# Two recurrence jobs share one stretch of exponentials and roots in the turn of a hybrid diffusion backbone; gMLP inputs ahead of the gates, last scans in the second Fourier stage

### What does this kernel compute?

```python
for l in range(2):
    h = ffn_sublayer(h, ...); hc = ffn_sublayer(hc, ...)
    xa, ga, u, v, f = split(rmsnorm_adaln(h) @ w_in)      # 512, 512, 256, 256, 256 columns
    y_lru = lru_branch(xa, ...)                            # both directions, added
    y_a = y_lru * gelu(ga)
    y_b = gelu(u) * (W_s gelu(v) + b)                      # chunks of 128 tokens
    y_c = real(fft2(f))                                    # over 4096 tokens and 64 channels
    h = h + gate * (concat(y_a, y_b, y_c) @ w_out)
    h = ffn_sublayer(h, ...)
def rglru_direction(xc, ...):                              # xc: width-4 convolution of xa
    r, i = sigmoid(gates[0]), sigmoid(gates[1])
    a = exp(-8 * r * softplus(-lam))
    b = sqrt(1 - a * a) * i * xc
    h[t] = a[t] * h[t-1] + b[t]                            # a scan, forward or reversed
```

### What was edited?

In the turn of both layers:

- Job 0 and 1 (`cc < 2`) compute the square of `a` on VectorE (a new step `decay_sq`) instead of ScalarE.
- Decays of both jobs and then roots of both jobs stand together in one lambda of `part_b`, without a unit between; their `fin` steps follow in the third run, and the gates of job 1 go to the second run. `y` of both, and all of jobs 2 and 3 up to the last root, are in `part_c`.
- `fin` and `y` of job 3 go behind the first unit of the second Fourier stage.
- First run: `f`, `v` and two of the four `u` units of the block before. Second run: `f` of the last block, the two other `u` units, `ga0` and `ga1` of the block before, with `gp` from 0.4 to 0.95. Third run: `u`, `v`, `ga0`, `ga1` of the last block.

```diff
--- before.py
+++ after.py
@@ -1067,9 +1067,13 @@
         def decay():
             for part in parts:
                 d, tok, n, rows, col, first = part
-                s = P.step("decay_exp", (("decay", "decay", 2),), l=l, cc=cc, d=d, n=n, rows=rows, col=col, tanh=job["tanh"],
-                           s_free=home_free(rows[2]))
+                split_sq = mode == "turn" and cc < 2
+                s = P.step("decay_exp", (("decay", "decay", 1 if split_sq else 2),), l=l, cc=cc, d=d, n=n, rows=rows, col=col,
+                           tanh=job["tanh"], s_free=home_free(rows[2]), dve=split_sq)
                 job["decay", d, tok] = s["decay"]
+                if split_sq:
+                    s = P.step("decay_sq", ("decay_sq",), n=n, rows=rows, col=col, decay=s["decay"], s_free=home_free(rows[2]))
+                    job["decay", d, tok] = s["decay_sq"]
             for part in parts:
                 d, tok, n, rows, col, first = part
                 s = P.step("lru_in", ("lru_in",), src=job["src"], n=n, row=rows[1], col=col, c0=tok - xtok, xc=job["xc"],
@@ -1637,7 +1641,7 @@
         ny, nx = n1, n2
         rest5 = mix_rest(lsb, l, n1, here=True)
         nsteps = norm_steps(lsb, lslot, l, 1, n1, "mix")
-        run(rest["f"] + rest["ga0"] + rest["u"], [(0.1, nsteps[0])], spread(nsteps[1:], 0.15, 0.6))
+        run(rest["f"] + rest["v"] + rest["u"][:2], [(0.1, nsteps[0])], spread(nsteps[1:], 0.2, 0.8))
 
         (tokA, mA, _), = conv_range(lsb, desc, False, True)
         (offA, nA, _, _), = [g for g in lsb["segs"] if g[3] == 0]
@@ -1663,20 +1667,25 @@
         xas[3]()
         J = jobs
         g0, g1, g2, g3 = [j["gates"] for j in jobs]
-        part_a = [g0[0], convs[2], J[2]["cast"], *g0[1:], convs[3], J[0]["decay"]]
-        part_b = [*g1, J[0]["root"], J[0]["fin"], J[3]["cast"], J[1]["decay"]]
-        part_c = [J[0]["y"], *g2, J[1]["root"], J[1]["fin"], J[1]["y"], J[2]["decay"]]
-        part_c += [*g3, J[2]["root"], J[2]["fin"], J[2]["y"], J[3]["decay"], J[3]["root"], J[3]["fin"], J[3]["y"]]
+        part_a = [*g0, convs[2], J[2]["cast"], *g1, convs[3]]
+        both = [J[0]["decay"], J[1]["decay"], J[0]["root"], J[1]["root"]]
+        part_b = [J[3]["cast"], lambda: [f() for f in both], J[0]["fin"], J[1]["fin"]]
+        part_c = [J[0]["y"], J[1]["y"], *g2, J[2]["decay"], *g3, J[2]["root"], J[2]["fin"], J[2]["y"], J[3]["decay"], J[3]["root"]]
         qorder = [0, 1, 2, 3] if not desc else [3, 2, 1, 0]
         gp = gmlp_steps(prev, l, wide=True)
         gl = gmlp_steps(lsb, l, y=(ny, offC))
-        run(rest5["f"] + rest["ga1"] + rest["v"], spread(part_a, 0.0, 1.0))
+        run(rest5["f"] + rest["u"][2:] + rest["ga0"] + rest["ga1"], spread(part_a, 0.0, 1.0), spread(gp, 0.4, 0.95))
         for w_, qc in enumerate(qorder):
             ft_load(qc, n2, w_)
-        run(rest5["ga0"] + rest5["ga1"] + rest5["u"] + rest5["v"], spread(gp, 0.0, 0.4), spread(part_b, 0.0, 1.0))
+        run(rest5["u"] + rest5["v"] + rest5["ga0"] + rest5["ga1"], spread(part_b, 0.0, 0.6))
         load_y(c0sb, ny, here=True)
-        run(fourier_a(l, qorder), spread(gl, 0.0, 0.3), spread(part_c, 0.0, 0.9))
-        run(fourier_b(l, 0, (ny, offC)) + ([] if desc else fourier_edge(l, (ny, offC))))
+        run(fourier_a(l, qorder), spread(gl, 0.0, 0.3), spread(part_c, 0.0, 0.85))
+        fb0 = fourier_b(l, 0, (ny, offC))
+        fb0[0]()
+        J[3]["fin"]()
+        J[3]["y"]()
+        fb0[1]()
+        run([] if desc else fourier_edge(l, (ny, offC)))
         fb2 = fourier_b(l, 1) + fourier_b(l, 2) + fourier_b(l, 3)
         fb2[0]()
         run(wout_units(c0sb, slot, l, ny, short=True))
@@ -2005,6 +2014,8 @@
             ch = M.CH2[:, s["l"], s["d"], s["cc"]:s["cc"] + 1]
             w.wait_ge(*s["tanh"])
             e.activation(r, r, AF.Exp, bias=ch, scale=ch).then_inc(S["decay"], 1)
+            if s["dve"]:
+                continue
             w.each(s["s_free"])
             w.wait_ge("decay", s["decay"][1] - 1)
             e.activation(sq, r, AF.Square).then_inc(S["decay"], 1)
@@ -2193,6 +2204,12 @@
                 edge = sb[:, 0:1]
             w.wait_ge("scan", done + 2)
             e.tensor_copy(M.state[:, d, cc:cc + 1], edge).then_inc(S["scan"], 1)
+        elif kind == "decay_sq":
+            n, c = s["n"], s["col"]
+            r = M.scratch(s["rows"][0])[:, c:c + n]
+            w.each(s["s_free"])
+            w.wait_ge(*s["decay"])
+            e.tensor_tensor(M.scratch(s["rows"][2])[:, c:c + n], r, r, ALU.mult).then_inc(S["decay_sq"], 1)
         elif kind == "lru_sum":
             n, c = s["n"], s["col"]
             sb = M.scratch(s["row"])[:, c:c + n]
```

### What does the profiler show before the change?

The page is one execution under the profiler, slowest core; times in us unless marked ns, Lnnn a source line. Parts: engine busy times, 40 slices in busy tenths (PEclk is TensorE's granted clock), DMA queues, the critical chain, the costliest instruction groups (busy, mean ns, idle before and its releaser), DMA issues.

```text
span 4972.8 us, 83789 instructions; the slowest of 8 cores (4930.4 to 4972.8 us)
## 1 busy us (share of the span) xinstructions
PE 4757.1 (96%) x29146; PEld 2766.8 (56%) x29319; DVE 1980.5 (40%) x2973; ACT 1861.6 (37%) x2804; POOL 1012.5 (20%) x951
## 2 busy tenths in 40 slices
PE   6998999999989999999999999999998999999998
PEld 3564556565545666555546656566544446556554
DVE  3225354435444433423222353434445443443422
ACT  2235353524644332322122353534446543342421
POOL 1413031312112121211121131212211131231220
PEclk9999999999999999999999999999999999999999
DMA  9988687987747866867675665656566554444534
GB/s 202 174 190 218 170 218 195 202 194 212 238 134 194 221 174 196 191 177 193 151 220 151 180 193 171 189 168 176 172 196 208 186 171 146 163 144 154 168 107 155
DMA packets 334456, 902.83 MB, mean 182 GB/s; under 512 B 36704, under 2 KB 98528, under 8 KB 332896
## 3 DMA queue, kind: packets, MB, share of 16 engines
q1 hardware_dynamic: 289680, 754.31, 47.9%
q0 software_dynamic: 44368, 143.15, 19.0%
HBM read 898.05 MB, written 200.59 MB: 221 GB/s over the span
## 4 chain that ended last, share of the span: by engine, by line
PE 77%; DMA 10%; DVE 5%; issue 3%; ACT 3%; POOL 1%; SPq 1%; DVEq 0%; ACTq 0%; POOLq 0%; another core or an unknown queue 0%
PE ps L1751 21%; PE ps L1756 21%; PE ps L1769 19%; PE ps L1780 5%; PE ps L1801 5%; DMA arena<-wgu_s 3%; PE ps L1790 2%; DMA wdn_s<-arena 2%; DMA wgu_s<-arena 1%; DMA arena<-wgu_h 1%; PE ps L1892 1%; DVE arena L2189 1%; DVE arena L2183 1%; DMA arena<-win_s 1%; DMA arena<-wmod_h 1%
## 5 line engine op out<-in xcount | busy, mean ns | idle before, releaser
L1751 PE MATMUL ps<-arena 128*128 128x384 bf16 (+2 forms) x7500 | 1434.6, 334 | 66.4 <-DMA arena<-wgu_s 23.6
L1756 PE MATMUL ps<-arena 128*128 128x384 bf16 (+2 forms) x7556 | 1441.6, 334 | 19.4 <-DVE arena L2071 18.7
L1769 PE MATMUL ps<-arena 128*128 128x384 bf16 (+2 forms) x7529 | 1302.7, 332 | 13.5 <-DVE arena L2080 8.4
L2071 DVE TENSOR_TENSOR arena<-arena,ps 128x384 bf16<-128x384 bf16 (+2 forms) x946 | 534.5, 568 | 1780.1 <-PE ps L1756 1388.4
L1751 PEld LDWEIGHTS ps<-arena 128*128 128x128 bf16 x7568 | 735.5, 98 | 599.8 <-issue 81.4
L1756 PEld LDWEIGHTS ps<-arena 128*128 128x128 bf16 x7568 | 743.4, 98 | 568.0 <-issue 39.2
L1769 PEld LDWEIGHTS ps<-arena 128*128 128x128 bf16 x7568 | 739.2, 98 | 548.9 <-issue 18.2
L1925 ACT ACTIVATE arena<-ps 128x384 bf16<-128x384 f32 (+2 forms) x946 | 469.6, 501 | 1532.5 <-PE ps L1751 1471.7
L2294 POOL TENSOR_TENSOR arena<-arena 128x768 f32<-128x768 f32 (+3 forms) x282 | 496.4, 1760 | 2079.5 <-ACT arena L1936 2066.0
L1936 ACT ACTIVATE arena<-arena 128x768 f32<-128x768 f32 (+2 forms) x336 | 267.1, 795 | 757.4 <-DVE arena L2080 441.9
L2080 DVE SCALAR_TENSOR_TENSOR arena<-ps,arena 128x384 f32<-128x384 f32 (+2 forms) x344 | 216.5, 630 | 565.8 <-PE ps L1769 565.4
(11 more groups left out here) (119 smaller groups left out, 2667.1 us busy)
## 6 DMA issues: line engine op xcount, KB each, us to landing
arena<-wgu_s SPq DMA_DIRECT2D x497, 512.0 KB, 5.4
arena<-wdn_s SPq DMA_DIRECT2D x360, 352.0 KB, 4.4
arena<-wmod_h POOLq DMA_DIRECT2D x72, 512.0 KB, 9.6
hT<-arena SPq DMA_DIRECT2D x48, 768.0 KB, 8.8
arena<-hT SPq DMA_DIRECT2D x96, 384.0 KB, 5.9
arena<-win_s SPq DMA_DIRECT2D x66, 512.0 KB, 5.6
wgu_s<-wgu_h POOLq DMA_DIRECT2D x66, 512.0 KB, 10.5
arena<-xc_d SPq DMA_DIRECT2D x64, 384.0 KB, 7.6
```

The lines of the kernel that those rows point to most:

```text
L1751: mm = e.matmul(M.PS[s["b0"]][:, 0:n], ap[:, kc * 256:kc * 256 + 128], x[:, kc, off:off + n], start=(kc == 0), stop=(kc == KC - 1))
L1756: mm = e.matmul(M.PS[s["b1"]][:, 0:n], ap[:, kc * 256 + 128:kc * 256 + 256], x[:, kc, off:off + n], start=(kc == 0), stop=(kc == KC - 1))
L1769: mm = e.matmul(ps[:, 0:n], ap[:, jj * 128:jj * 128 + 128], M.hid[:, j, off:off + n], start=(j == 0), stop=(j == JC - 1))
L2071: e.tensor_tensor(M.hid[:, s["j"], off:off + n], M.sg[s["q"]][:, 0:n], M.PS[s["b1"]][:, 0:n], ALU.mult).then_inc(S["hid"], 1)
```

### How long did it take before?

| | us |
|---|---|
| median of three runs | 4973.12 |
| lowest, highest | 4964.58, 4992.46 |
| the profiled execution | 4974.35 |
| its span on the slowest core (core 6) | 4972.8 |
| the spans of the eight cores | 4930.4 to 4972.8 |

### What did the forecast say?

TensorE, 96% busy, was taken to lose 18 us per layer in the turn to waits and low clock. Gains of 2 x 6.9 less 0.8 made 13.0 us: 4961.4 profiled, median 4960 us, range 4942 to 4976.

### Faster or slower?

Run time stayed within half a per cent, down by 0.38%.

The changed kernel took 4956.62 us (median of 10 runs) and the kernel before 4982.11 us (10 runs beside them). The ratio of comparable runs is **0.9962, interval 0.9944 to 0.998**, so 10 to 28 us less, 19 in the middle; the forecast was 13.0. The profiled execution took 4956.55 us, its span on core 7 is 4955.0 us.

What follows compares the result with a forecast made beforehand.

Steps and rivals of the forecast that it cites:

- the 0.6 of the first two runs: First and second run of units: 0.3 us for normalized rows plus 0.3 us for a gate pair's cast, lost per layer.
- the gelu: Third run: TensorE waits 2.3 us (1 to 5) for a v unit's gelu behind ScalarE's stretch of exps and roots.
- the first casts: First Fourier stage, first gate pair: TensorE idle 1 to 3 us for casts queued behind the scans of jobs 0 and 1.
- The third job's exps: First Fourier stage behind the sixth unit: exps hold ScalarE from t = 31.9 to 36.2, a wait of 1.2 us.
- its scans: First Fourier stage, fifteenth unit: third job's scans hold VectorE from t = 43.7 to 49.1, a wait of 1.0 us.
- the last copy: End of first Fourier stage: ScalarE's last copy ends at t = 54.8, some 2.4 us after TensorE; the second stage starts then.
- Seven table loads: ScalarE over the turn: 10 loads of 1.28 us become 7, 3.85 us less.
- nothing in layer 0 and 0.8 us in layer 1: Output projection behind the second stage: wait for the fourth job's scans and GpSimd's product, 0.8 us lost in layer 1 only.
- With the low clock at the start: Second Fourier stage: first unit's mirror ends at 5.9 us, scans at 11.3, GpSimd's product at 12.6.
- (b): Rival: waits in the turn only move, each drawing low clock up to 2 us; gain 0 to 3 a layer, 4970 us; chance 0.18.
- (a): Rival: engines stay ahead and the stage's waits nearly vanish; gain 2 x 13, 4947 us; chance 0.17.
- (c): Rival: Fourier tables, issued behind edge stores of scans, come late in the first stage; slower, 4989 us; chance 0.05.

Runs made afterwards that it cites:

- the kernel with the squares back: Changed kernel with the squares of jobs 0 and 1 back on ScalarE; turns of both layers 222.8 us, against 218.7 changed.
- the second scans later: Changed kernel with job 1's scans and product moved behind the fourth unit of the first Fourier stage; turns 218.7 us.
- pairs: Changed kernel with exps and roots of jobs 2 and 3 paired, their squares on VectorE, job 2's scans behind unit 12; turns 217.4 us.
- squares back: Changed kernel with jobs 2 and 3 paired and last scans directly behind the last casts, but squares of jobs 2 and 3 on ScalarE; turns 215.5 us.

### Why was the prediction right, and where not?

**The sum.** 13.0 us forecast, 13.1 measured in the turns. Per layer: ahead of the stage 2.9 us to be lost (2.3 and the 0.6 of the first two runs), 3.1 measured; in the stage 38.6 us predicted (54.8 less 16.2), 38.3 measured. The 0.6 us are right by sum only: a new wait of 0.30 us for GpSimd in the first run was seen (0.3), but in the second run no new one (0.59 us for VectorE stands there in both kernels), and 0.4 us of the 3.1 are in no wait.

**The times.** The stage starts at t = 16.4 (16.2 forecast), the second stage at 54.5 (54.8).

**The waits.** For the gelu 2.34 us (2.3). For the first casts 2.28 and 0.47 (1 to 3). The third job's exps 1.20 (1.2), its scans 0.90 (1.0), the last copy 2.04 (2.4). Seven table loads. The casts' waits of 3.85 and 5.55 us are gone, and it was this step that mattered most. That it came out so close has a reason, as each term was a queue of instructions with durations from rows, and some luck: on VectorE the scans of jobs 0 and 1 start at t = 12.2 and not 13.3, since two inputs took 1.28 us and not 1.70, and they hold it for 11.5 us and not 10.8.

**Where it missed.** The output projection was to wait "nothing in layer 0 and 0.8 us in layer 1", with 12.6 us of second stage ahead of it. On core 7 it waits 0.72 and 1.44 us, and comes 13.7 us behind the start of the second stage in both layers. The term was too small at two ends. VectorE's timeline in layer 0 above shows the mirror from 1405.19, so its end comes 6.5 us behind 1399.04 and not 5.9; and from there the scans, the product on GpSimd and 0.47 us up to the matmul at 1412.77 make 7.2 us, where 6.7 were forecast:

```profile
1411.15 1.15 POOL L2355 TENSOR_TENSOR arena<-arena 128x512 bf16<-128x512 f32 x1 [16.30 <-DVE arena L2222]
```

That is 1.1 us a layer on a core with the low clock. Where the clock stays up, as in the kernel with the squares back, 80 matmuls take 11.32 us and the wait of 0.73 us makes 12.0. The means of eight cores, 12.5 and 12.4, are a mixture of the two and meet the forecast (12.6 and 12.5) by that alone, which is luck. Scans ahead of the mirror took 2.6 us off the turns, 2.0 of it in layer 1's C (10.4).

**The clock.** "With the low clock at the start" of the second stage held on core 7 (0.57), but in each layer on two of the eight cores only. In the first stage the price of rival (b), up to 2 us behind each new wait, was not paid: of the 38.1 us of layer 0 there are 1.0 left without the idle time listed (6.9 us) and the 30.2 us of work; before it were 7.4 of 48.4, without the waits of the earlier trace rows and 0.43 us more at 1382.50. In layer 1 it is 1.0 of 38.4 now and 4.7 of 48.3 before, by the same count. So of the 10 us by which the stage is shorter, 4 and 6 are idle time on these cores (5.5 as a mean of all), and the rest is time that the low clock had taken. The two can't be added up as separate gains, though. In the kernel before, core 6 ran the 20 matmuls behind the wait of 2.27 us in 6.07 us and then waited 3.85 us; core 3 ran them in 4.48 us and waited 5.23. The stage took 48.4 and 47.9 us: what the low clock took there was mostly taken off the wait for VectorE behind it.

**What the working didn't say.** It gave one gain for all parts, and the parts are very unequal. The move of the last scans alone gives 9.1 to 9.5 us; without it the rest gives 0.4 us, or some 3 by the estimate above; with it the rest gives 3.6 to 4.0 more. And that much is what the squares' move is worth: with the squares on ScalarE the kernel with one piece of exps and roots takes 222.8 us, and the last scans alone 222.4 and 222.8. So as long as the squares stay in it, the one piece with its three loads fewer (3.85 us of ScalarE in each layer) wins nothing over the last scans alone; which of the pairing and the moved units wins and which loses there, no run shows. The prediction did name the last copy as what sets the second stage's start; that most of what is won earlier is waited away there as long as scans stand in between was not drawn from it.

**The rivals.** (a) did not come: five waits remain, and three attempts on them (the second scans later, pairs, squares back) moved them or changed the engine that ends them. (b), 0 to 3 us a layer, holds for the rest of the change without the last scans. (c): the edge stores went out at 1359.15 and 1365.26 as worked out (t = 15.5 and 20.9 for the scans' ends; the stores came at 14.6 and 20.7), and the tables landed in time. The margin is thin: in six kernels made from the changed one single cores waited for a table, once for 3.15 us.

**The table load.** A switch cost 1.28 us and 0.01 to 0.02 us on either side; seven loads of it are in the rows above. By this the price of 3.85 us for three loads holds. The Trainium skill (page ScalarE: Activation LUTs, section What ACT_TABLE_LOAD costs) adds a drain of about 1.38 us per switch; the trace after does not agree either, as a stretch of 9.0 us of three loads, four exps and four roots has no room for it.

### What carries over to other kernels?

When an engine's buffers are emptied by two others, look first at what stands ahead of the **last** empties before a point where everything is needed: moving a block of work behind that point gave 9.1 to 9.5 us here, while nearly all that was won upstream of it was waited away without that move. Work out each queue from durations of the trace, and expect a wait that is attacked in the middle of such a stage to move to the next job or the other engine. Measure the stretch that was changed on every core, since the whole time can't tell 4 us in 5000.

### What did the runs show that I had not expected?

**The clock after a short wait.** A wait of 2.28 us and one of 2.34 us left TensorE at a granted clock of 1.00 (the windows above), where in the kernel before 1.79 and 2.41 us stood ahead of stretches at 0.57 and 0.50; behind 5.49 us it was 0.66. And the second stage's 80 matmuls took 13.01 us on core 7 behind 2.04 us, with a clock of 0.57, but 11.32 us behind 2.03 us in the kernel with the squares back, core 7 too, with 1.00 over the 4 us from 1409.90. On cores 6 and 3 of the kernel before, the same wait of 2.27 and 2.28 us was followed by 20 matmuls in 6.07 and in 4.48 us. The length of the wait alone does not tell it.

**A scan that takes longer.** VectorE's scans of 513 columns took 1.29 us, but one took 1.99 us, so the scans of two jobs came to 11.5 us instead of 10.8. GpSimd's product for job 0 was running when it started:

```profile
1362.50 1.34 POOL L2355 TENSOR_TENSOR arena<-arena 128x512 bf16<-128x512 f32 x1 [13.11 <-DVE arena L2222]
1362.93 1.99 DVE L2200 TENSOR_TENSOR_SCAN arena<-arena 128x513 f32<-128x513 f32 x1
```

It is so in both layers on all eight cores (1.99 or 2.00 us). In the kernel before no product runs beside a scan of the turn, and none takes over 1.29 us; with the scans of job 1 moved to later, they take 1.29 us again. With the squares back on ScalarE, core 7, the product starts while the scan is under way: the scan keeps its 1.29 us, the product takes 1.82 us instead of 1.15, and VectorE's next product 1.22 us instead of 0.69. So here the instruction that started first went on, and the other engine's took longer; no run was made for this alone.
